# Moving tiles of weights and activations by 64 to 256 bytes in SBUF

**Trace summary.** The page is one execution under the profiler, slowest core; times in us unless marked ns, Lnnn a source line. Parts: engine busy times, 40 slices in busy tenths (PEclk is TensorE's granted clock), DMA queues, the critical chain, the costliest instruction groups (busy, mean ns, idle before and its releaser), DMA issues.

```text
span 1336.7 us, 22765 instructions
## 1 busy us (share of the span) xinstructions
PE 1141.0 (85%) x9669; PEld 901.7 (67%) x9669; DVE 734.5 (55%) x1115; ACT 487.2 (36%) x657; POOL 2.7 (0%) x11
## 2 busy tenths in 40 slices
PE   7999989997647375565638999999999999999998
PEld 6998878983213131221213998899998998899997
DVE  6487755852101010110102999887777899777776
ACT  4543435330000000000002556644556556644444
POOL 0000000000000000000000000000000000000000
PEclk9999999998877687787779999999999999999999
DMA  8942225999999999999999735576656535576650
GB/s 271 284 153 65 65 78 208 339 421 423 427 427 427 428 426 426 429 427 426 427 424 380 250 122 165 179 214 190 189 160 203 158 125 163 172 214 193 190 158 32
DMA packets 180986, 349.52 MB, mean 261 GB/s; under 512 B 8140, under 2 KB 154737, under 8 KB 167954
## 3 DMA queue, kind: packets, MB, share of 16 engines
q1 hardware_dynamic: 180394, 347.40, 71.3%
q10 hardware_dynamic: 488, 0.62, 0.2%
HBM read 346.93 MB, written 3.43 MB: 262 GB/s over the span
## 4 chain that ended last, share of the span: by engine, by line
PE 65%; DMA 17%; DVE 3%; issue 2%; SPq 1%; ACT 1%; DVEq 1%; ACTq 0%
PE ps L2876 25%; PE ps L2912 11%; DMA expert_ring<-in_w_expert_up 7%; PE ps L2059 6%; DMA expert_top<-in_w_expert_up 4%; PE ps L2090 3%; DMA expert_early<-in_w_expert_up 2%; DMA expert_ring<-in_w_expert_gate 2%; PE ps L225 2%; PE ps L2047 2%; PE ps L2104 2%; PE ps L1708 2%; PE ps L2850 2%; PE ps L2888 2%; PE ps L254 1%
## 5 line engine op out<-in xcount | busy, mean ns | idle before, releaser
L2059 PE MATMUL ps<-expert_ring,w_slot 128*32 128x512 f32 x640 | 115.3, 717 | 95.5 <-DMA expert_ring<-in_w_expert_gate 42.7
L2132 DVE TENSOR_TENSOR hT<-ps,hT 128x512 f32<-128x512 f32 x8 | 8.5, 1067 | 341.8 <-PE ps L2059 341.8
L3224 DVE TENSOR_TENSOR w_lo<-expert_early,w_hi 128x2048 fp32r<-128x2048 f32 x80 | 182.8, 2291 | 24.1 <-ACT w_hi L3018 20.6
L3018 ACT ACTIVATE w_hi<-expert_early 128x2048 fp32r<-128x2048 f32 x80 | 153.1, 1920 | 52.6 <-PE ps L2912 30.9
L2059 PEld LDWEIGHTS ps<-expert_ring,w_slot 128*32 128x32 f32 x640 | 30.3, 129 | 159.7 <-issue 159.6
L2876 PE MATMUL ps<-x_hi,w_hi 128*128 128x256 f32 x960 | 131.6, 280 | 0.0
L2876 PE MATMUL ps<-x_hi,w_lo 128*128 128x256 f32 x960 | 129.2, 277 | 0.0
L2876 PE MATMUL ps<-x_lo,w_hi 128*128 128x256 f32 x960 | 129.2, 277 | 0.0
L2876 PEld LDWEIGHTS ps<-x_hi,w_hi 128*128 128x128 f32 x960 | 120.5, 188 | 3.7 <-issue 1.6
L2876 PEld LDWEIGHTS ps<-x_lo,w_hi 128*128 128x128 f32 x960 | 118.5, 188 | 0.0
L2876 PEld LDWEIGHTS ps<-x_hi,w_lo 128*128 128x128 f32 x960 | 118.5, 188 | 0.0
(11 more groups left out here) (531 smaller groups left out, 2073.8 us busy)
## 6 DMA issues: line engine op xcount, KB each, us to landing
expert_ring<-in_w_expert_gate SPq DMA_DIRECT2D x22, 2048.0 KB, 29.0
expert_ring<-in_w_expert_up SPq DMA_DIRECT2D x18, 2048.0 KB, 28.4
expert_early<-in_ffn_up SPq DMA_DIRECT2D x36, 1024.0 KB, 6.0
expert_ring<-in_w_expert_down SPq DMA_DIRECT2D x14, 2048.0 KB, 30.0
w_slot<-in_w_in SPq DMA_DIRECT2D x26, 1024.0 KB, 5.5
expert_early<-in_w_in SPq DMA_DIRECT2D x20, 1024.0 KB, 5.4
expert_early<-in_ffn_down SPq DMA_DIRECT2D x18, 1024.0 KB, 5.0
expert_early<-in_w_expert_gate SPq DMA_DIRECT2D x6, 2048.0 KB, 26.2
```

The costliest lines, as they stand in the source:

```text
L2059: mm = pe.matmul(m.ps[rows_of(e), b, :], x_quad[:, k, rows_of(e)], w[e][:, k, :], start=(k == 0), stop=(k == KC - 1))
L3018: act.activation(w_hi[:, half_slot(l, i), :], raw_slot(m, i), ACT.Copy).then_inc(S["w_hi"], 1)
L3224: dve.tensor_tensor(w_lo[:, s, :], raw_slot(m, i), w_hi[:, s, :].bitcast(F32), ALU.subtract).then_inc(S["w_lo"], 1)
```

**Old kernel.**

| what | value |
|---|---|
| median of 3 runs | 1338.24 us (1336.6 to 1338.47) |
| the profiled execution's own time | 1338.47 us |
| its span in the trace | 1336.7 us |
| TensorE busy (matmul) | 1141.0 us, 85% |
| VectorE busy | 734.5 us, 55% |
| ScalarE busy | 487.2 us, 36% |
| mean granted clock of TensorE | 0.936 |
| read from HBM | 346.93 MB |

**Reference program.**

```python
def hybrid_layer(x, ...):
    h = rms_norm(x, norm1_gain)
    p = h @ w_in                                   # 1024 x (2304 + 1824 + 2048)
    ...                                            # attention and recurrence on parts of p
    mixed = gates[..., :D] * y_att + gates[..., D:] * y_rwkv
    x = x + mixed @ w_out
    x = x + hierarchical_moe(rms_norm(x, norm2_gain), ...)   # 32 experts of 1024 x 512, top 2
    return x
# then two layers, each:
#   s = rms_norm(x) @ w_in_2 (12 slices of 256)  -> conformer conv, stick-breaking attention,
#   retention, short conv -> @ w_out_2 -> norm, add
#   rms_norm(x) @ ffn_up_2 (2 x 2816) -> conv of 3 taps, silu(gate) * up -> @ ffn_down_2 -> norm, add
```

**Patch.** Nine addresses or fillers change, and nothing else. Worked out from the program, with `m.room_at` = 56640 in both kernels, the start addresses in bytes in a partition are:

| tile (stage) | before | after | before mod 128 | after mod 128 |
|---|---|---|---|---|
| ring_at: expert_early, expert_ring, gate_pair0 and 1, w3_pair, the recurrence's tiles | 81536 | 81792 | 0 | 0 |
| x1_hi, x1_lo (first projection) | 212800 | 212928 | 64 | 64 |
| branch_hi, branch_lo (mix) | 147264 | 147392 | 64 | 64 |
| w_hi (layers) | 56704 | 56640 | 0 | 64 |
| w_lo (layers) | 114304 | 114624 | 0 | 64 |
| x_hi, x_lo (layers) | 139072 | 139264 | 64 | 0 |
| hid_hi, hid_lo (layers) | 172352 | 172416 | 64 | 0 |

`w_slot` (64 mod 128), the first projection's `w1_hi` and `w1_lo` (0) and `mixed_hi` (64) stay where they are. The small tiles of the layers behind `x_lo` move with it by 192 bytes, or by 64 where they lie behind the removed filler.

```diff
@@ mix_part @@
-    room = Room(nc, m.ring_at + 64 * KB + 192)
+    room = Room(nc, m.ring_at + 64 * KB + 64)
     branch_hi, branch_lo = room("branch_hi", [P, 6, SEQ], F32R), room("branch_lo", [P, 6, SEQ], F32R)
@@ layers_part @@
-    w_hi = Room(nc, m.room_at + 64)("w_hi", [P, SPLIT, KC * 256], F32R)
-    ctx.enter_context(nc.sbuf_tensor("below_layers", [P, (m.ring_at - m.room_at + EARLY * 16 * KB) // 4], F32))
+    w_hi = Room(nc, m.room_at)("w_hi", [P, SPLIT, KC * 256], F32R)
+    ctx.enter_context(nc.sbuf_tensor("below_layers", [P, (m.ring_at - m.room_at + EARLY * 16 * KB) // 4 + 16], F32))
     w_lo = sb_r("w_lo", [P, SPLIT, KC * 256])
-    sb("beside_w_lo", [P, 48])
+    sb("beside_w_lo", [P, 16])
     x_hi = sb_r("x_hi", [P, KC, SEQ])
     x_lo = sb_r("x_lo", [P, KC, SEQ])
...
         silu = ffn.enter_context(nc.sbuf_tensor("silu2", [P, 2, SEQ], F32))
-        ffn.enter_context(nc.sbuf_tensor("below_hid", [P, 32], F32))
         hid_hi = ffn.enter_context(nc.sbuf_tensor("hid_hi", [P, 4, SEQ], F32R))
@@ program @@
-            m.ring_at = (nc.sbuf_usable_end - 9 * 16 * KB - 192 - 128) // 256 * 256 + 128
+            m.ring_at = (nc.sbuf_usable_end - 9 * 16 * KB) // 128 * 128
...
-            top = Room(nc, m.ring_at + 8 * 16 * KB + 192)
+            top = Room(nc, m.ring_at + 8 * 16 * KB + 64)
             m.x_hi, m.x_lo = (top(n, [P, KC, SEQ], F32R) for n in ("x1_hi", "x1_lo"))
```

**Effect.** The edit cost 0.69% of the run time.

The changed kernel is slower: 1347.58 us (median of 6 runs, 1346.26 to 1347.66) against 1338.49 us for the kernel before in the same comparison (median of 6, 1336.6 to 1338.81). The ratio is 1.0069, with a 95% interval of 1.0058 to 1.0080. The profiled execution of the changed kernel took 1345.28 us, with a span of 1343.5 us, 6.8 us more than the 1336.7 us of before. That execution is 2.3 us under the median of its kernel, while the one of before stands at its median, so the traces show 6.8 of the 9.1 us between the medians; no trace shows where the rest lies.

A forecast was written before the change was run, and what follows sets the result against it. TensorE was taken to bound the layers and DMA the stage from 283 to 740 us; with address effects put at 0, the terms summed to 0 us: 1338.2 us, predicted as 1338 us, between 1332 and 1345.

The forecast's parts named there:

- What bounds the layers: Two layers, 740 to 1336 us: TensorE is the bound, busy for 588 of 596 us at a granted clock of 1.00.
- The DMA-bound stage from 283 to 740 us: Ahead of the layers: DMA engines busy all the time at 421 GB/s; the change moves only where bytes land.
- That only single instructions could change, and that VectorE's would not: No instruction, byte or wait changes; VectorE's 98 subtractions keep a median of 2293 ns with raw source at 0 or 64.
- the term of TensorE's time by address: TensorE's matmuls: weights and activations swap places modulo 128, their distance of 64 bytes is kept; 0 us.
- the 3 ns: First projection (L595): 276 ns streaming activations, 279 ns streaming weights; taken for order of work, otherwise up to 9 us in L2876.
- The strongest way to the other side: L2876's 2880 matmuls run at 281 ns if the streamed operand's place counts: 14 us, 1352 us; chance of slower 0.24.
- The hope that the down products would give back 3 us: Down products (L2912), median 392 to 394 against a least of 388 ns: return about 3 us if place counted.

**Why the prediction was wrong.**

The prediction was 1338 us, no change, in a range of 1332 to 1345 us; the measured 1347.58 us lies outside, and slower.

**What bounds the layers was right.** TensorE was taken as the bound from 740 us on, busy for 588 of 596 us at a granted clock of 1.00. The loss came just there: from their first matmul to the end the layers took 601.4 us before and 608.6 us after, without a new wait. The DMA-bound stage from 283 to 740 us, read as indifferent to where its bytes land, was so within what can be told: with the earlier stages' tiles moved and the layers' addresses put back modulo 256, the kernel took 1.0011 times the time of before (1.0000 to 1.0021).

**That only single instructions could change, and that VectorE's would not, was right.** The subtraction that makes w_lo had a mean of 2291 ns in both kernels.

**The step that failed is the term of TensorE's time by address, put at 0.** The prediction looked at places and distances modulo 128 alone: the distance of 64 bytes modulo 128 between each weight tile and its activations is kept, weights and activations change places, and the 3 ns by which two groups of the same shape differed were taken for the order of work. Modulo 256 that distance is not kept everywhere: hid goes from 64 to 128, and its distance from w_hi (activations minus weights) from -64 to +64. That term measured 7.2 us in the traces of the layers (601.4 to 608.6). A kernel with weights and activations on the changed kernel's places modulo 128, but with all distances modulo 256 as before, took 1339.03 us (ratio 1.0012) and had the old pace of 113 ns from one matmul to the next in its feed-forward parts. The kernel before with x, hid and the small tiles behind x moved 128 bytes up, so that x and hid are at +64 from their weights, took 1349.67 us, ratio 1.0106, and all 60 of its units (48 matmuls in a row that stream x over loaded weights) ran at 118 ns.

**The 3 ns were in view, and were put down to the wrong thing.** The trace of before had 276 ns where the first projection streams activations and 279 ns where it streams weights, and the prediction took that for the order of work. In all five kernels with x1 moved by 128 bytes, in the same order of work, the first of the two is 279 ns. The second is 276 ns in two of them and 281 ns in three, with the same addresses in that stage, so it goes by something else than place and order. A group of instructions that runs at two paces on the same shapes was the sign.

**The strongest way to the other side had the right direction and number of nanoseconds, for a wrong reason.** It priced 2880 matmuls at 5 ns more, 14 us, if the streamed operand's place modulo 128 counted. That place does not count, by the kernel of 1339.03 us. And 42 of the 60 units ran at the slow pace after, but 12 did already before: 30 x 48 x 4.5 ns is 6.5 us, less 0.4 us because the first pass of 8 matmuls behind each of 18 down products had been at 116 ns before. The busy time of these matmuls rose by 6.0 us, from 390.0 to 396.0; that of the down products, which multiply hid by the weights, by 1.4 us (144.3 to 145.7). The hope that the down products would give back 3 us had the wrong sign.

**The main cause is hid's move.** In the changed kernel hid_hi and hid_lo come to stand at 128 modulo 256, +64 from w_hi. Their down products slow down from 229 to about 232 ns, and behind them the up products (x by the weights, the feed-forward part's first products) run at 118 ns instead of 113, all 36 units. With hid alone put 128 bytes higher in the changed kernel, the time was 1338.67 us, a ratio of 1.0000 (0.9990 to 1.0010) to the kernel before, and the up products, which do not read hid, were back at 113 ns. With hid alone 128 bytes higher in the kernel before, the time rose to 1343.49 us, ratio 1.0057 (1.0040 to 1.0074). The second half of the proof is weaker than the first: there 20 of the 36 up units were slow, changing at each down product, and all of them in the changed kernel, where w_hi and w_lo are also 128 bytes out of step.

The traces of the eight kernels, by their places modulo 256:

| kernel | w_hi | w_lo | x | hid | slow units, of 60 | of them behind down products, of 36 | the layers, us |
|---|---|---|---|---|---|---|---|
| before | 128 | 128 | 64 | 64 | 12 | 0 | 601.4 |
| the changed one | 64 | 192 | 0 | 128 | 42 | 36 | 608.6 |
| changed, the layers' places put back | 128 | 128 | 64 | 64 | 15 | 0 | 602.0 |
| changed, w_lo moved | 64 | 64 | 0 | 128 | 29 | 20 | 606.2 |
| changed, w_lo and hid moved | 64 | 64 | 0 | 0 | 8 | 0 | 599.9 |
| changed, hid moved | 64 | 192 | 0 | 0 | 6 | 0 | 599.7 |
| before, hid moved | 128 | 128 | 64 | 192 | 32 | 20 | 607.3 |
| before, x and hid moved | 128 | 128 | 192 | 192 | 60 | 36 | 613.5 |

**Place or distance was not separated.** In every one of these kernels hid stands at 0 or 64 where its distance from w_hi is -64, and at 128 or 192 where it is +64. So hid's own place modulo 256 explains the slow units as well as its distance from w_hi. In the changed kernel with hid alone moved, x and hid are at +64 from w_lo, and no unit behind a down product is slow; this speaks against a rule by the distance to either half. The weights' place is not without effect: with hid at 128, 36 units are slow with w_lo at 192, and 20 with w_lo at 64.

**The first projection also became slower, at no price that shows.** The median duration of its products that stream activations goes from 276 to 279 ns, but the layers begin at 734.9 us in this trace and at 735.3 us in that of before, behind the stage that waits for DMA.

The Trainium skill, "TensorE: Matmul & The Clock Gate", section "Step-by-step: what each phase is for", says that TensorE has two independent SBUF read ports, so that loading the next tile's weights takes no read bandwidth from the running matmul. That rule alone gives no reason for a pace that depends on where the operands start, and the runs show one: with x and hid at +64 from the weights all 60 units of load and matmul pairs go at 118 ns, and in the kernel before, at -64, 48 of the 60 go at 113 ns. Whether the cause lies in the SBUF reads or elsewhere in TensorE no run here shows.

What stays open: whether place or distance counts, what in TensorE holds the state, and why 12 units in the kernel before stand at 118 ns. A wait or a different kind of matmul between the units goes with the changes of pace in the traces, but this was only observed, not tried. The state can also differ at equal addresses: with hid alone moved in the kernel before, the layers' first three units, ahead of any use of hid, ran at 118 ns instead of 113.

**What to carry to other kernels.**

When tiles are moved in SBUF, keep the start of each operand modulo 256, not only modulo 128, in every product of a chain bound by TensorE: with the layers' starts so kept this kernel was within about 0.2% of the time of before, and with moves of 128 bytes up to 1.1% slower. Look at the starts of successive matmuls: the stream here had two paces, 113 and 118 ns for 256 columns, with no wait to give it away. A product's pace can be set by the product ahead of it, so an address is to be judged by the whole chain: a filler of 128 bytes below the operand of the short down products was worth 9 us, mostly in the up products that do not read it. If a profile shows two durations for the same shape, find out what tells them apart before calling a change of addresses neutral. And before a rule is drawn from such runs, look whether another quantity, here hid's own place, moved with the one that it names.

**What the runs showed of the hardware that was not expected.**

- The pace of pairs of a weight load and a float32r matmul of 256 columns takes one of two values, 113 or 118 ns, at a granted clock of 1.00; with 512 columns, averaged over a down product, it is 229 ns with hid at 0 or 64 modulo 256 and 232 to 233 ns with hid at 128 or 192.
- With x and hid at 192 and the weights at 128 modulo 256 all 60 units that stream x ran at 118 ns, while the four units of the values products, which load x and stream the weights, ran at 113 ns. So which side is the slow one depends on which operand is streamed.
- The pace outlasts the unit and passes to the next product. With hid at 128 or 192 and x at 0 or 64 it turned from slow to fast and back at each down product in turn, in two kernels whose tiles stand 64 bytes apart modulo 256.
- Starts 64 bytes lower throughout the layers modulo 256 (weights 128 to 64, x and hid 64 to 0) cost nothing: the layers took 599.9 us against 601.4.
- VectorE's and ScalarE's large instructions of the layers kept their times: the 128x2048 subtraction had a mean of 2291 ns both times, and ScalarE's rounding one of 1920 ns before and 1919 ns after.
